# The start of a two-block transformer kernel: two of nine modulation vectors up front, the third later, and the first two norms by turns

**Profile.** The page is one execution under the profiler, slowest core; times in us unless marked ns, Lnnn a source line. Parts: engine busy times, 40 slices in busy tenths (PEclk is TensorE's granted clock), DMA queues, the critical chain, the costliest instruction groups (busy, mean ns, idle before and its releaser), DMA issues.

```text
span 2997.2 us, 33955 instructions
## 1 busy us (share of the span) xinstructions
PE 2822.1 (94%) x13328; PEld 2205.9 (74%) x13328; DVE 1130.6 (38%) x1845; ACT 788.3 (26%) x1093; POOL 865.4 (29%) x246
## 2 busy tenths in 40 slices
PE   7799999997999999999989999799988898899997
PEld 1688888885898867786768887587546685677775
DVE  1776566335237954102431111411223333342323
ACT  1211111123314332331222212321246322332322
POOL 0232222232221224340434344232000251334433
PEclk9899999998999999996999999898679899999999
DMA  8234433133240034450223332231000231233331
GB/s 291 85 112 125 128 112 120 56 64 54 45 70 2 1 55 96 81 96 28 86 76 91 98 96 84 60 98 57 1 0 1 71 113 56 57 98 94 97 86 60
DMA packets 291849, 232.37 MB, mean 78 GB/s; under 512 B 8724, under 2 KB 282264, under 8 KB 291736
## 3 DMA queue, kind: packets, MB, share of 16 engines
q1 hardware_dynamic: 263216, 204.19, 26.1%
q10 hardware_dynamic: 28520, 26.59, 2.8%
HBM read 228.66 MB, written 2.10 MB: 77 GB/s over the span
## 4 chain that ended last, share of the span: by engine, by line
issue 77%; POOL 14%; PE 8%; DVE 1%; POOLq 0%; ACT 0%; DVEq 0%; ACTq 0%
POOL w_l L565 14%; PE bank L947 1%; PE bank L1122 1%; PE bank L1108 1%; PE bank L932 1%; PE bank L934 1%; PE bank L933 1%; PE bank L1092 1%; PE bank L1089 1%; PE bank L1106 0%; PE bank L1112 0%; PE bank L1080 0%; POOLq L572 0%; PE bank L1110 0%; PE bank L975 0%
## 5 line engine op out<-in xcount | busy, mean ns | idle before, releaser
L565 POOL TENSOR_TENSOR w_l<-raw,w_h 128x2048 fp32r<-128x2048 f32 x178 | 831.1, 4669 | 1972.9 <-ACT w_h L612 1972.9
L947 PE MATMUL bank<-xn_h,w_h 128*128 128x512 f32 x1824 | 735.5, 403 | 83.0 <-DVE xn_l L1522 33.9
L947 PE MATMUL bank<-xn_l,w_h 128*128 128x512 f32 x1824 | 727.9, 399 | 0.0
L947 PE MATMUL bank<-xn_h,w_l 128*128 128x512 f32 x1824 | 727.2, 399 | 0.0
L612 ACT ACTIVATE w_h<-raw 128x2048 fp32r<-128x2048 f32 x178 | 340.5, 1913 | 697.7 <-PE bank L947 610.6
L947 PEld LDWEIGHTS bank<-xn_h,w_h 128*128 128x128 f32 x1824 | 347.2, 190 | 177.7 <-issue 76.4
L947 PEld LDWEIGHTS bank<-xn_l,w_h 128*128 128x128 f32 x1824 | 347.1, 190 | 84.7 <-issue 1.2
L947 PEld LDWEIGHTS bank<-xn_h,w_l 128*128 128x128 f32 x1824 | 346.6, 190 | 85.3
L947 PE MATMUL bank<-hid_h,w_h 128*128 128x512 f32 x720 | 290.4, 403 | 6.6 <-DVE hid_l L1776 2.8
L947 PE MATMUL bank<-hid_l,w_h 128*128 128x512 f32 x720 | 285.5, 396 | 0.0
L947 PE MATMUL bank<-hid_h,w_l 128*128 128x512 f32 x720 | 285.3, 396 | 0.0
(11 more groups left out here) (301 smaller groups left out, 3618.5 us busy)
## 6 DMA issues: line engine op xcount, KB each, us to landing
raw<-in_w_ffn_in SPq DMA_DIRECT2D x88, 512.0 KB, 5.0
raw<-in_w_in SPq DMA_DIRECT2D x88, 512.0 KB, 6.3
ada_w<-in_w_ada ACTq DMA_DIRECT2D x24, 1024.0 KB, 5.1
raw<-in_w_up SPq DMA_DIRECT2D x44, 512.0 KB, 4.9
raw<-in_w_ffn_out SPq DMA_DIRECT2D x32, 512.0 KB, 4.3
buf<-in_w_ada SPq DMA_DIRECT2D x6, 2048.0 KB, 19.6
raw<-in_w_out SPq DMA_DIRECT2D x16, 512.0 KB, 4.4
raw<-in_w_mkv SPq DMA_DIRECT2D x16, 512.0 KB, 4.4
```

The costliest lines, as they stand in the source:

```text
L565: nc.gpsimd.tensor_tensor(w_l[slot][:, :], raw[slot][:, :], w_h[slot][:, :].bitcast(F32), ALU.subtract).then_inc(lo_ready, 1)
L947: ins = pe.matmul(banks(slot, seg)[n], w[slot][:, ws], x[part][:, xs], start=opens, stop=(kt == ph.kts - 1 and w is w_l), skip_group_check ...
```

**Old kernel.**

- time, median of three executions: 3003.03 us (3002.55 to 3004.39)
- span of the profiled execution: 2997.2 us
- TensorE busy: 2822.1 us (94%)
- VectorE busy: 1130.6 us (38%)
- ScalarE busy: 788.3 us (26%)
- GpSimd busy: 865.4 us (29%)
- DMA moved: 232.37 MB, mean 78 GB/s

**Computes.**

```python
h = x + grid_pos_emb(rows)[None]            # 8 rows x 64 columns of the grid
hc = ctx
mods   = jnp.split(silu(c) @ w_ada + b_ada, 9, axis=-1)            # w_ada: 1024 x 9216
mods_c = jnp.split(silu(c_ctx)[None] @ w_ada + b_ada, 9, axis=-1)
h  = ffn_sublayer(h,  mods[0],   mods[1],   mods[2],   g_ffn1, w_ffn1_in, w_ffn1_out)
hc = ffn_sublayer(hc, mods_c[0], mods_c[1], mods_c[2], g_ffn1, w_ffn1_in, w_ffn1_out)
...                                         # rest of block one, and block two

def ffn_sublayer(h, shift, scale, gate, g, w_in, w_out):
    hn = rmsnorm(h, g) * (1.0 + scale[:, None, :]) + shift[:, None, :]
    a, b = jnp.split(hn @ w_in, 2, axis=-1)
    return h + 0.5 * gate[:, None, :] * ((silu(a) * b) @ w_out)

def grid_pos_emb(rows):                     # half of the features depend on t // 64 alone,
    ...                                     # the other half on t % 64 alone
    return jnp.concatenate([sin(ar), cos(ar), sin(ac), cos(ac)], axis=-1)
```

**Modification.**

- Up front only two of the nine vectors (shift and scale) are computed, from four 2 MB pieces of `w_ada` instead of six, in one group. The third (the gate) joins the chunks on VectorE: 28 chunks instead of 24, of which 12 instead of 8 are for ctx too, beside the units of the first five phases; the gate is derived after the first phase.
- The eight partial products of a piece no longer all write PSUM rows 0 to 7. The stationary operand is widened from 8 to 32 columns, and tile kt writes rows 32(kt mod 4) to 32(kt mod 4)+31, that is, one of four groups of 32 columns of the array. The four partial sums are added when the rows are turned into columns: the product with a part of the unit matrix becomes one with `fold`, which sums over the groups.
- In SyncE's queue ctx and x come before the pieces of `w_ada`, not between the second and third.
- The 2 MB position table is no longer read whole. ScalarE's queue fetches the part that depends on the grid column (64 numbers for each of 512 features) and, in four transfers of single 4-byte numbers, the part that depends on the grid row (8 numbers for each of 512 features); VectorE adds both by broadcast, in two instructions.
- TensorE's order: the squares of ctx, piece 0, the squares of x, pieces 1 to 3.
- The first two norms go by turns: ctx tile 0, x tile 0, ctx tile 1, and so on; the first product waits for both tiles with the same number. ScalarE rounds the second weight unit after these norms instead of between them.

```diff
-N_CHUNK = (NMOD - 3) * D // CHUNK
+GRID = 64
+ADA_UNITS = 4
+N_CHUNK = (NMOD - 2) * D // CHUNK
...
-        pos = place("pos", KT * S, at_xl)
+        pos_row = place("pos_row", KT // 2 * (S // GRID), at_xl)
+        pos_col = place("pos_col", KT // 2 * GRID, at_xl + TILE)
...
-        silu_c = place("silu_c", KT * 4 * 8, at_xh + TILE)
+        silu_c = place("silu_c", ADA_UNITS * KT * 32, at_xh + TILE)
+        fold = place("fold", 2 * ADA_UNITS, reserve(2 * ADA_UNITS * 4))
...
         m = 0
-        for i, ph in enumerate([st for st in stages if isinstance(st, Phase)][:4]):
+        for i, ph in enumerate([st for st in stages if isinstance(st, Phase)][:5]):
             ph.more["ada"] = m
             m += ph.n
-        assert m == N_CHUNK
-        stages.insert(stages.index(ph) + 2, dict(stage="ada_rest"))
+            if i == 0:
+                stages.insert(stages.index(ph) + 1, dict(stage="ada_gates"))
+        assert m >= N_CHUNK
+        stages.insert(stages.index(ph) + 1, dict(stage="ada_rest"))
...
+        first_norms[0].group, first_norms[1].inner = first_norms, True
+        first_norms[1].next_phase.wait_for = ("norms", 0)
...
-        CTX_CHUNKS = 2 * D // CHUNK
+        CTX_CHUNKS = 3 * D // CHUNK
...
+        def turns(group):
+
+            return [(n, k) for k in range(group[0].tiles) for n in group]
...
-            def ada_unit(u, slot):
-                if u >= 4:
-                    sp.wait_ge(ada_mm, u - 3)
-                view = buf[ada_slots[slot]][:, :].rearrange("p (k n) -> p k n", n=512)
-                sp.dma_start(view, w_ada[:, :, u * 512:(u + 1) * 512]).then_inc(ada_in[slot], 16)
-
-            for u in range(2):
-                ada_unit(u, u)
+            def ada_unit(u):
+                view = buf[ada_slots[u]][:, :].rearrange("p (k n) -> p k n", n=512)
+                sp.dma_start(view, w_ada[:, :, u * 512:(u + 1) * 512]).then_inc(ada_in[u], 16)
+
             sp.dma_start(hctx[:, :].rearrange("p (k n) -> p k n", n=C),
                          d["ctx"].rearrange("(k p) n -> p k n", p=P)).then_inc(ctx_in, 16)
             sp.dma_start(resid[:, :].rearrange("p (k n) -> p k n", n=S),
                          d["x"].rearrange("(k p) n -> p k n", p=P)).then_inc(x_in, 16)
-            sp.dma_start(pos[:, :].rearrange("p (k n) -> p k n", n=S),
-                         d["pos"].rearrange("(k p) n -> p k n", p=P)).then_inc(x_in, 16)
-            for u in range(2, sum(ADA_GROUPS)):
-                ada_unit(u, u % 4)
+            for u in range(ADA_UNITS):
+                ada_unit(u)
...
-                                      [:, :, bass.ds(ada_chunk(ph, k) * CHUNK + 3 * D, CHUNK)]).then_inc(ada2_in, 16)
+                                      [:, :, bass.ds(ada_chunk(ph, k) * CHUNK + 2 * D, CHUNK)]).then_inc(ada2_in, 16)
...
+            at_grid = d["pos"].rearrange("(k p) (r c) -> p k r c", p=P, c=GRID)
+            act.dma_start(pos_col[:, :].rearrange("p (k c) -> p k c", c=GRID), at_grid[:, KT // 2:KT, 0, :])\
+                .then_inc(pos_in, 16)
+            for k in range(KT // 2):
+                act.dma_start(pos_row[:, k * (S // GRID):(k + 1) * (S // GRID)], at_grid[:, k, :, 0],
+                              allow_slow_non_contiguous=True).then_inc(pos_in, 16)
...
-            for g in range(4):
-                to = silu_c[:, g * KT * 8:(g + 1) * KT * 8].rearrange("p (k w) -> p w k", w=8)[:, 2 * g:2 * g + 2]
+            for g in range(ADA_UNITS):
+                to = silu_c[:, g * KT * 32:(g + 1) * KT * 32].rearrange("p (k w) -> p w k", w=32)[:, 2 * g:2 * g + 2]
...
+                        if first and ph.wait_for[0] == "norms":
+                            pe.wait_ge(xn_ready, 2 * (kt + 1))
...
+            def ada_unit(g):
+
+                pe.wait_ge(ada_in[g], 16)
                 for kt in range(KT):
-                    o = (g * KT + kt) * 8
-                    ins = pe.matmul(bank[0][0:8, :], silu_c[:, o:o + 8],
-                                    buf[ada_slots[g]][:, kt * 512:(kt + 1) * 512], start=(g == 0 and kt == 0),
-                                    stop=(g == ADA_GROUPS[grp] - 1 and kt == KT - 1))
+                    o, j = (g * KT + kt) * 32, kt % 4
+                    ins = pe.matmul(bank[0][32 * j:32 * j + 32, :], silu_c[:, o:o + 32],
+                                    buf[ada_slots[g]][:, kt * 512:(kt + 1) * 512], start=(g == 0 and kt < 4),
+                                    stop=(g == ADA_UNITS - 1 and kt >= 4))
                 ins.then_inc(ada_mm, 1)
...
             pe.wait_ge(const_in, 16)
-            for g in range(ADA_GROUPS[0]):
-                if g == 2:
-                    for n in first_norms:
-                        for k in range(n.tiles):
-                            add_square(n, k)
-                ada_unit(0, g)
-            for g in range(ADA_GROUPS[1]):
-                ada_unit(1, g)
-                if g == 0:
-                    ada_turn(0)
-            ada_turn(1)
-            pe.wait_ge(ada_taken, 2)
+            for n in first_norms:
+                if n.seg == "x":
+                    ada_unit(0)
+                for k in range(n.tiles):
+                    add_square(n, k)
+            for g in range(1, ADA_UNITS):
+                ada_unit(g)
+            pe.wait_ge(ada_row, 1)
+            pe.wait_ge(fold_ready, 1)
+            for n in range(4):
+                ins = pe.matmul(bank[1][:, n * 8:n * 8 + 8], ada_rows[:, n * P:(n + 1) * P], fold[:, :], start=True,
+                                stop=True)
+            ins.then_inc(ada_turned, 1)
+            pe.wait_ge(ada_taken, 1)
...
-                for k in range(n.tiles + 1):
-                    if k < n.tiles:
-                        if k >= 2 or n.tile_base:
-                            dve.wait_ge(xn_ready, n.tile_base + max(k - 1, 0))
-                        ins = nc.vector.scalar_tensor_tensor(tmp[k % 2][:, 0:T], n.src(k), n.gain(k), rstd[:, 0:T],
-                                                             ALU.mult, ALU.mult)
+                order = turns(n.group)
+                for i in range(len(order) + 1):
+                    if i < len(order):
+                        m, k = order[i]
+                        T = m.tokens
+                        if i >= 2 or n.tile_base:
+                            dve.wait_ge(xn_ready, n.tile_base + max(i - 1, 0))
+                        ins = nc.vector.scalar_tensor_tensor(tmp[i % 2][:, 0:T], m.src(k), m.gain(k),
+                                                             rstds[m.stream][:, 0:T], ALU.mult, ALU.mult)
...
-            dve.wait_ge(x_in, 32)
-            nc.vector.tensor_tensor(resid[:, :], resid[:, :], pos[:, :], ALU.add).then_inc(pos_added, 1)
+            dve.wait_ge(const_in, 16)
+            nc.vector.tensor_reduce(fold[:, :], const("ident").rearrange("p (j r) -> p r j", r=32)[:, 0:2 * ADA_UNITS],
+                                    AX.X, ALU.add).then_inc(fold_ready, 1)
+            dve.wait_ge(x_in, 16)
+            dve.wait_ge(pos_in, 16 * (1 + KT // 2))
+            by_row = resid[:, 0:KT // 2 * S].rearrange("p (r c) -> p r c", c=GRID)
+            by_col = resid[:, KT // 2 * S:KT * S].rearrange("p (k r c) -> p k r c", k=KT // 2, c=GRID)
+            nc.vector.tensor_tensor(by_row, by_row, pos_row[:, :].unsqueeze(2).to_broadcast([P, KT // 2 * (S // GRID), GRID]),
+                                    ALU.add).then_inc(pos_added, 1)
+            nc.vector.tensor_tensor(by_col, by_col, pos_col[:, :].rearrange("p (k c) -> p k c", c=GRID).unsqueeze(2)
+                                    .to_broadcast([P, KT // 2, S // GRID, GRID]), ALU.add).then_inc(pos_added, 1)
             for n in first_norms:
                 root(n)
 
             dve.wait_ge(vec_in, 16)
 
-            for grp, units in enumerate(ADA_GROUPS):
-                dve.wait_ge(ada_mm, sum(ADA_GROUPS[:grp + 1]))
-                nc.vector.tensor_copy(ada_rows[0:8, :], bank[0][0:8, :]).then_inc(ada_row, 1)
-                dve.wait_ge(ada_turned, grp + 1)
-                o = VCOL["b_ada"] + grp * 16
-                bias = vec[:, o:o + 4 * units].rearrange("p (g n) -> p g n", n=4)
-                turned = bank[1][:, 0:32].rearrange("p (n g w) -> p g n w", n=4, w=2)[:, 0:units]
-                to = mods[:, grp * 32:grp * 32 + 8 * units].rearrange("p (g n w) -> p g n w", n=4, w=2)
-                for w in range(2):
-                    ins = nc.vector.tensor_tensor(to[:, :, :, w], turned[:, :, :, w], bias, ALU.add)
-                ins.then_inc(ada_taken, 1)
-            dve.wait_ge(ada_taken, len(ADA_GROUPS))
+            dve.wait_ge(ada_mm, ADA_UNITS)
+            nc.vector.tensor_copy(ada_rows[:, :], bank[0][:, :]).then_inc(ada_row, 1)
+            dve.wait_ge(ada_turned, 1)
+            bias = vec[:, VCOL["b_ada"]:VCOL["b_ada"] + 2 * KT].rearrange("p (g n) -> p g n", n=4)
+            turned = bank[1][:, 0:32].rearrange("p (n g w) -> p g n w", n=4, w=2)
```

(94 more changed lines are left out.)

8 lines of the change are left out of this document (2 added, 6 removed).

**Effect.** The kernel now needs 0.95% less time.

| | before | after |
|---|---|---|
| time, median of four executions | 3003.70 us (3002.55 to 3004.39) | 2974.49 us (2972.39 to 2977.66) |
| ratio, 95% interval | | 0.9905 (0.9891 to 0.9919) |
| span of the profiled execution | 2997.2 us | 2973.3 us |
| first product of the feed-forward layer | 92.11 us | 59.59 us |

The time fell by 29.2 us. In what follows a piece is one of the 2 MB parts of `w_ada` from which the modulation vectors are made, and its products are the eight that TensorE runs on it.

The account below looks back on a forecast made before the run. TensorE is gapless after the feed-forward layer's first product, so savings lie in the chain ahead: 37 us earlier, less some 3 us (first unit) and about 2 us (small products), net about 31; predicted 2972 us, between 2962 and 2984.

Parts of the forecast that it names:

- Where the gain lies: Ahead of the feed-forward layer's first product, at 92.11 us before; TensorE is gapless afterwards; start near 55, 37 us earlier.
- The groups run side by side: Products of w_ada pieces on TensorE: if the four column groups run beside each other, remaining pieces cost little TensorE time.
- The price of the other case: Column groups one after another: three pieces behind the squares of x, first product near 65 us, net about 22 us.
- The transfers decide: Start of kernel: about 12 MB at 387 GB/s end near 35 to 40 us; first weight unit comes at 45 to 50.
- The single numbers of the position table: Row table transfers at the start: 4,096 single numbers add about 12 us, at 47 ns per packet.
- Norms by turns: Between first norm and first product: norms by turns need about 3 us instead of 14.3.
- The longer first unit: First weight unit: eight paired norms and a collision with GpSimd make it some 3 us longer, an estimate.
- The gate's chunks: After the start: four more chunks add about 2 us of small products.

**Why the prediction came out right, and where its steps did not.**

The time, 2974.5 us, lies 2.5 us from the 2972 that were forecast. The main cause of the gain is that four of the products that make the modulation vectors now run beside each other in four groups of 32 columns of the array. With only that taken back, the changed kernel took 2998.25 us, 0.9989 of the kernel before timed beside it, so that some 3 of the 29 us are left; with only that put into the kernel before, it took 2987.64 us, 0.9954. The groups alone give 14 us and all the rest together 3; the other 12 us need both. At the first product of the feed-forward layer the traces show where: the groups alone start it 12.4 us earlier, since the products still end at about 58 us only, VectorE then loses 3.5 us beside GpSimd, and the norms keep their old order; all the rest alone starts it 11.4 us earlier, with 27.8 us of these products on TensorE in its way; both together start it 32.5 us earlier. What the other parts of the change cost afterwards is paid with the groups or without them: the lead falls by 8.4 us in the changed kernel, and by 10.4 us, to 1.0, with the groups taken back.

That the forecast came so near is in part luck. The prediction's own terms are a start 37 us earlier less 3 and less 2, which is 32 (it says about 31). In the traces they are 32.5 less 8.4, which is 24.1: both went against the forecast. The timed gain is 29.2 us because the kernel before ran about 5 us longer in its timed executions than in its profiled one. Where these 5 us lie is not shown. (An execution's time is 1.8 us more than its span.)

- **Where the gain lies: right.** The prediction put all of it ahead of the first product of the feed-forward layer. The start of that product, 92.11 us before, is 59.59 now, 32.5 us earlier where 37 were forecast, and what follows only gives back.
- **The groups run side by side: right, as the likelier case.** Three 2 MB pieces of `w_ada` took 5.36 us on TensorE with four groups and 20.79 us with one, a factor of 3.88. The Trainium skill, "TensorE: Matmul & The Clock Gate", section "Part 3: Packing small matmuls — row/col tiling", says that products at different tile positions run at the same time, and gives 2.38 times for three column tiles of 32; this trace agrees, and shows nearly the full factor for four.
- **The price of the other case: wrong.** The prediction said that groups one after another would start the first product near 65 us and leave 22 us. With the four groups alone taken back, so that all products write the same rows, it started at 80.75 and about 3 us were left. The step that failed added about 10 us for three pieces; all four are on the chain, because the first of them stands on TensorE between the squares of ctx and of x, and 27.8 us instead of 7.3 move the start by 21.2 us, the whole difference.
- **"The transfers decide": wrong, though the number came near.** The prediction took the landing of the first weight unit, at 45 to 50 us, plus 7 us for its rounding and rest, as the path to a first product near 55. It put the wait for the gate weights at nothing. With the transfers left as they are and only the rounding of the gate weights moved behind the squares on ScalarE, the first product started at 52.61 instead of 59.59 and the time was 2969.7 us. In that run the unit had landed by 42.38; in the changed kernel ScalarE took it up at 48.82, with no wait for a transfer. What decided in the changed kernel was an instruction order: ScalarE waited until 31.47 us for 8 KB of gate biases before it squared the first ctx tile, though ctx landed at about 10 us. Those bytes had landed at 16.4 us before. The transfers stand close behind: with the rounding moved, ScalarE waits for the first weight unit, and the work on its rest on GpSimd costs VectorE 3.4 of the 10.4 us won.
- **The single numbers of the position table: the term was mis-sized.** The prediction gave 4,096 packets of 4 bytes 12 us of the DMA engines' time at 47 ns each. ScalarE's queue had 5,880 packets in the first 45 us at 10.0% of 16 engines, which is 12 ns each and 3 us for the 4,096. Their cost lies elsewhere: ScalarE is in their issue for 7.2 us, the position add starts at 24.70 us, when they are in, and the gate biases behind them land at 31.5 us, where they land at 17.3 with the whole 2 MB table read instead. In this kernel the small table gains nothing that can be measured: with the whole table it took 2972.4 us and the first product started 4.2 us earlier. With the small table and the gate weights rounded later that product started 2.8 us earlier still, so a gain of the small table is hidden by ScalarE's wait; how large it is was not run.
- **Norms by turns: right.** From the first norm to the first product it took 2.9 us instead of 14.3. Undone alone, the kernel took 2985.1 us, 10.6 us more. Of the 14.3 us, 3.7 were not norms: the instruction that made the rest of the first x tile took 4.47 us beside the work on the second weight unit on GpSimd, and takes 0.75 now that this work comes behind the norms. The next item is the price of that order.
- **The longer first unit: right in size, wrong in place.** The prediction gave back 3 us in the first unit, for norms by pairs and a collision with GpSimd. The first unit took 18.81 us, as it had before (18.79). What was lost instead are 3.3 us of TensorE's waiting ahead of the second unit: ScalarE rounds that unit only after all sixteen norm tiles, at 75.10, so that its rest is ready at 81.6. With the old order of the norms there was no such wait.
- **The gate's chunks: mis-sized.** 2 us were forecast for four more chunks. The runs show eight steps of 0.44 us, 3.5 us: four for the added chunks, and four because chunks 8 to 11 now need their small products for ctx too. With three vectors up front and 24 chunks, all else as changed, these steps were gone. But that version took 2985.4 us, 10.9 us more than the changed kernel, so it does not pay to make the third vector up front: its two pieces can only be fetched when the first two are used, and the first weight unit comes behind them.
- **Not foreseen: 1.7 us at the next norms.** For the same 12.4 us of TensorE's work the granted clock was 0.74 in a 20 us window instead of 0.83. In the 5 us that begin 10 us into that window it was 0.96 in the kernel before and 0.72 in the changed one. The six other traces have the same work there: with 0.90 and 0.87 in the same 5 us the lead over the kernel before fell by 0.4 and 0.7 us, with 0.68 to 0.64 by 2.0 to 2.3. So the loss goes with the clock, which no run set on purpose; and as the kernel before was traced once, and its clock there was the highest of the eight, it is not shown that the change is to blame.

In the traces the sum is 32.5 at the first product, less 3.2 at the second unit, 3.5 for small products and 1.7 at the next norms: 24.1 us, against 23.9 between the spans.

**What to carry to other kernels.**

A product with few stationary columns that is summed over many tiles can be spread over four column groups by its output rows, at the price of one small summing product; where the chain runs over it, as here, that can be worth more than all reordering around it (14 us alone, against 3), and the two together more than their sum (29). Count every instruction that stands between two links of the chain on the same engine, also one that belongs to another chain. And before transfers are named as the limit, look for the wait ahead of the first useful instruction of each engine: a small transfer late in a queue, waited for early in program order, can hold the start: here 8 KB held TensorE's first instruction for more than 11 us (32.66 us, against 21.00 with the wait moved). And when a start moves forward, look at what it now meets: with that wait moved, 3.4 of the 10.4 us won on TensorE went to one small VectorE instruction that now ran beside GpSimd's.

**What the runs showed of the hardware that was not expected.**

- Four column groups gave 3.88 times for three pieces (20.79 to 5.36 us) and 3.67 times for one (7.05 to 1.92 us), in fp32 with all 128 rows in use.
- After a wait for a transfer a piece in column groups took 3.64 us instead of 1.92 in the run with three vectors, with the granted clock at 0.50 (the window from 60 to 65 us), which is the lower of the two levels, 1.2 GHz; in the run with the whole table one took 3.49 us at 0.54, and the next, after a wait of 1.8 us, 1.92. In the kernel before with the groups alone the first two pieces took 3.64 us each as well, but the trace gives a granted clock of 1.00 there; the cause of these two stays open.
- The 5,880 packets of ScalarE's queue, 4,096 of them of 4 bytes, took 12 ns of a DMA engine each on average, a quarter of a packet of the main queue, yet the 8 KB behind them in the queue came 15 us later than before.
- VectorE instructions of 0.17 us took 3.3 to 3.7 us when they met the 4.5 us subtraction on GpSimd, in three of the runs; norm instructions of 0.75 us took 4.47 to 4.99 in the kernel before and in three runs.
